# The products that spread the last gate's nine rows, moved from behind the output projection to ahead of the first gather

### What does this kernel compute?

```python
mod = silu(c) @ w_ada + b_ada                         # 1 prompt row, 8 sample rows
sh_a, sc_a, gt_a, sh_m, sc_m, gt_m = split(mod, 6)
...                                                   # token mixer
x = x + gt_a * (concat(y_pool, y_rwkv) @ w_out)       # output projection and its gate
h2 = rmsnorm(x) * norm2_g * (1 + sc_m) + sh_m
...                                                   # router: 2 of 16 experts for each token
ff = moe(h2)                                          # silu(h2 @ w_gate) * (h2 @ w_up) @ w_down
x = x + gt_m * ff                                     # the last gate
y = rmsnorm(x) * final_g
```

### What does the change do?

The eight products stand behind the last transposes of the rows (`rows_back`) and ahead of the first gather. ACT alone copies their results, behind its copies of the rows. The first product waits for all twelve of those copies, and the gather for all eight copies of the gate. The nine rows lie in partitions 64 to 72 of `x2`'s third tile, which the tokens do not use, and the products read those nine partitions alone instead of 128 partitions with zeros. The products use six banks of PSUM in turn instead of five. The waits of the transposes for the gate's banks go.

```diff
-    gtr = mg[:, :, :].rearrange("p k t -> p (k t)")[:, 0:D]
     hot = mt("hot", [P, 2, P])
+    gate9 = slice(C, C + NC9)
+    gtr = x2[gate9, 2, :]
...
-    GB = (7, 0, 1, 2, 3)
+    GB = (0, 1, 2, 3, 4, 5)
...
-            own(nc.gpsimd.memset(gtr[:, :], 0.0))
...
-            own(nc.gpsimd.memset(hot[0:1, 0, :], 1.0))
+            own(nc.gpsimd.memset(hot[C:C + 1, 0, :], 1.0))
...                                     # TensorE
-            pe.wait_ge(p_own, 2)
-            for q in range(8):
-                if q >= 5:
-                    pe.wait_ge((gm_ev, gm_ev2)[(q - 5) % 2], (q - 5) // 2 + 1)
-                nc.tensor.matmul(PS[:, GB[q % 5], :], hot[:, q // 4, :], gtr[:, 512 * (q % 4):512 * (q % 4) + 512],
-                                 start=True, stop=True).then_inc(t_gm, 1)
-
             pe.wait_ge(xn_ok, 3)
             for kp in range(8):
-                if kp == 2:
-                    pe.wait_ge(gm_ev2, 2)
-                elif kp == 3:
-                    pe.wait_ge(gm_ev, 3)
-                elif kp == 4:
-                    pe.wait_ge(gm_ev2, 3)
-                    pe.wait_ge(gm_ev, 4)
-                elif kp == 5:
-                    pe.wait_ge(gm_ev2, 4)
-                elif kp == 6:
+                if kp == 6:
                     pe.wait_ge(h_ev, 1)
...
             for q in range(8, 12):
                 rows_back(q)
+            for q in range(8):
+                pe.wait_ge(hb_ev, (6 + GB[q] if GB[q] else 12) if q < 6 else 12)
+                if q >= 6:
+                    pe.wait_ge(gm_ev, q - 5)
+                nc.tensor.matmul(PS[:, GB[q % 6], :], hot[gate9, q // 4, :], gtr[:, 512 * (q % 4):512 * (q % 4) + 512],
+                                 start=True, stop=True).then_inc(t_gm, 1)
             pe.wait_ge(hb_ev, 12)
+            pe.wait_ge(gm_ev, 8)
             gather(pe, 0)
...                                     # ACT
-            def gates(q):
-                act.wait_ge(t_gm, q + 1)
-                nc.scalar.copy(gtm[:, q // 4, 512 * (q % 4):512 * (q % 4) + 512], PS[:, GB[q % 5], :]).then_inc(gm_ev, 1)
-
-            for q in (0, 2):
-                gates(q)
             act.wait_ge(sd_ok, 1)
             nc.scalar.activation(ssq[:, 4:7], ssq[:, 0:3], ACT.Sqrt, bias=eps[:, 0:1], scale=1.0 / D).then_inc(ss_ok, 1)
             act.wait_ge(sd_ok, 2)
             nc.scalar.activation(h2[:, 1, :], x2[:, 1, :], ACT.Copy, scale=ssq[:, 5:6]).then_inc(xn_ok, 1)
-            for q in (4, 6):
-                gates(q)
...
                 nc.scalar.copy(h2[0:n, i, 512 * c:512 * c + 512], PS[0:n, 1 + q % 6, :]).then_inc(hb_ev, 1)
+            for q in range(8):
+                act.wait_ge(t_gm, q + 1)
+                nc.scalar.copy(gtm[:, q // 4, 512 * (q % 4):512 * (q % 4) + 512], PS[:, GB[q % 6], :]).then_inc(gm_ev, 1)
...                                     # VectorE
-            for q in (1, 3):
-                gates(q)
             ve.wait_ge(p_own, 1)
             ve.wait_ge(ss_ok, 4)
...
-            for q in (5, 7):
-                gates(q)
```

More of the change, by code:

```diff
@@ L1421, in phase_mix @@
      rt_ev, t_lg, lg_ok, sc_ok, t_hb, hb_ev, ch_ok, t_pos, be_ok, k_own, a_own, s_fg, s_fin, y_out, t_gt, gt_ev,
-     t_gm, gm_ev, gm_ev2, rz, gs_ok, h_ev2, hs_ev, t_sh, sh_ev) = (
+     t_gm, gm_ev, rz, gs_ok, h_ev2, hs_ev, t_sh, sh_ev) = (
         sem("m_" + n) for n in ("s_x s_br s_rt o_own p_own t_mix u_wo gated t_back x2_ok ss_ok sd_ok xn_ok t_h h_ev "
                                 "hm_ok t_rt rt_ev t_lg lg_ok sc_ok t_hb hb_ev ch_ok t_pos be_ok k_own a_own s_fg "
-                                "s_fin y_out t_gt gt_ev t_gm gm_ev gm_ev2 rz gs_ok h_ev2 hs_ev t_sh sh_ev").split())
+                                "s_fin y_out t_gt gt_ev t_gm gm_ev rz gs_ok h_ev2 hs_ev t_sh sh_ev").split())
     (pick_ok, t_pk, xs_ev, t_xt, xt_ev, act_ev, up_ev, gu_ok, t_at, at_ev, dn_ev, pw_ok, t_pw, pw_ev, t_sc, sc_ev,
@@ L1557, in _ @@
             own(nc.gpsimd.memset(hot[:, :, :], 0.0))
-            own(nc.gpsimd.memset(hot[0:1, 0, :], 1.0))
-            own(nc.gpsimd.affine_select(out=hot[:, 1, 0:C], in_=ones[:, 0:C], compare_op=ALU.is_ge, fill=0.0, base=8,
+            own(nc.gpsimd.memset(hot[C:C + 1, 0, :], 1.0))
+            own(nc.gpsimd.affine_select(out=hot[C:P, 1, 0:C], in_=ones[C:P, 0:C], compare_op=ALU.is_ge, fill=0.0, base=8,
                                         pattern=[[1, C]], channel_multiplier=-8))
-            own(nc.gpsimd.affine_select(out=hot[:, 1, 0:C], in_=hot[:, 1, 0:C], compare_op=ALU.is_ge, fill=0.0, base=-1,
-                                        pattern=[[-1, C]], channel_multiplier=8))
+            own(nc.gpsimd.affine_select(out=hot[C:P, 1, 0:C], in_=hot[C:P, 1, 0:C], compare_op=ALU.is_ge, fill=0.0,
+                                        base=-1, pattern=[[-1, C]], channel_multiplier=8))
             own(nc.gpsimd.memset(lower[:, :, :], 0.0))
@@ L1711, in _ @@
             act.wait_ge(p_own, 1)
-            nc.scalar.copy(gtr[0:NC9, :], PS[0:NC9, 4:8, :].rearrange("p c n -> p (c n)")).then_inc(gt_ev, 1)
+            nc.scalar.copy(gtr[:, :], PS[0:NC9, 4:8, :].rearrange("p c n -> p (c n)")).then_inc(gt_ev, 1)
             for h, (first, last) in enumerate(((0, 16), (16, 27))):
@@ L1796, in _ @@
             ve.sem_inc(gs_ok, 1)
[L1797 to L1800, removed]
             def turned(kp):
```

### What does the profiler show before the change?

How to read it: one execution, slowest core, us unless ns; L and a number is a source line. 1 busy time by engine, 2 the same in 40 slices (tenths; PEclk the granted TensorE clock), 3 DMA queues, 4 the chain that set the end, 5 groups by cost and what they waited for, 6 DMA issues and landing times.

```text
span 1835.6 us, 27859 instructions
## 1 busy us (share of the span) xinstructions
PE 1733.9 (94%) x11137; PEld 923.1 (50%) x11137; DVE 526.8 (29%) x1224; ACT 326.3 (18%) x696; POOL 307.6 (17%) x475
## 2 busy tenths in 40 slices
PE   4789999999999999998989999999999999999996
PEld 1357666666666666764433543534535345353342
DVE  1225145545655451115102112012111121111204
ACT  2001123323333231004100100010101101011003
POOL 0020012202222011000101304013031040220401
PEclk9899999999999999998999999999999999999998
DMA  9985278656776565830799999999999999999993
GB/s 305 406 311 153 73 216 252 199 178 222 219 239 205 182 190 147 292 108 28 320 428 428 427 427 428 428 428 421 429 429 428 428 425 430 428 428 428 428 428 135
DMA packets 173848, 573.95 MB, mean 313 GB/s; under 512 B 11811, under 2 KB 103293, under 8 KB 148227
## 3 DMA queue, kind: packets, MB, share of 16 engines
q1 hardware_dynamic: 169582, 563.93, 79.1%
q0 software_dynamic: 3040, 5.90, 1.1%
q10 hardware_dynamic: 1175, 3.40, 0.7%
HBM read 567.78 MB, written 5.65 MB: 312 GB/s over the span
## 4 chain that ended last, share of the span: by engine, by line
PE 43%; DMA 7%; ACT 1%; issue 0%; DVE 0%; SPq 0%; DVEq 0%; ACTq 0%
PE PS L2014 19%; PE PS L2047 12%; DMA ring<-in_w_up 7%; PE PS L1450 5%; PE PS L2001 4%; PE PS L1991 1%; PE PS L2037 1%; PE PS L2072 1%; ACT xs L2082 0%; DVE x L2189 0%; ACT xs L2081 0%; SPq L1439 0%; DVE x L2207 0%; DVEq L1936 0%; ACT ysb L2099 0%
## 5 line engine op out<-in xcount | busy, mean ns | idle before, releaser
L2014 PE MATMUL PS<-ring,xt 128*64 128x512 f32 x2048 | 493.7, 605 | 26.2 <-DMA ring<-in_w_up 25.4
L2014 PEld LDWEIGHTS PS<-ring,xt 128*64 128x64 f32 x2048 | 194.1, 138 | 292.1 <-issue 251.3
L2047 PE MATMUL PS<-ring,att 128*64 128x512 f32 x1024 | 227.5, 593 | 0.0
L770 PE MATMUL PS<-ring 128*64 128x320 f32 (+1 forms) x1134 | 218.5, 436 | 3.5 <-DMA ring<-in_w_in 2.8
L2247 POOL TENSOR_TENSOR x<-x,tmp 128x512 f32<-128x512 f32 (+1 forms) x84 | 106.3, 1265 | 600.1 <-DVE tmp L2142 600.1
L2047 PEld LDWEIGHTS PS<-ring,att 128*64 128x64 f32 x1024 | 116.8, 137 | 95.6 <-issue 58.3
L2153 DVE TENSOR_TENSOR sgt<-sgt,PS 64x1024 f32<-64x1024 f32 x16 | 19.4, 1213 | 426.2 <-ACT sgt L2088 426.2
L2142 DVE TENSOR_TENSOR tmp<-PS,catT 128x512 f32<-128x512 f32 (+1 forms) x84 | 57.9, 689 | 277.4 <-PE PS L2001 277.4
L770 PEld LDWEIGHTS PS<-ring 128*64 128x64 f32 (+1 forms) x1134 | 96.3, 148 | 45.3 <-issue 10.7
L2088 ACT ACTIVATE sgt<-PS 64x1024 f32<-64x1024 f32 x16 | 16.3, 1017 | 538.3 <-PE PS L2014 538.3
L1450 PE MATMUL PS<-h,pick 128*64 128x512 f32 x408 | 107.6, 603 | 2.5 <-DVE pick L1462 2.5
(11 more groups left out here) (476 smaller groups left out, 1845.5 us busy)
## 6 DMA issues: line engine op xcount, KB each, us to landing
ring<-in_w_up SPq DMA_DIRECT2D x64, 2048.0 KB, 16.3
ring<-in_w_gate SPq DMA_DIRECT2D x64, 2048.0 KB, 12.5
ring<-in_w_down SPq DMA_DIRECT2D x64, 2048.0 KB, 15.8
ring<-in_w_ada SPq DMA_DIRECT2D x43, 2048.0 KB, 11.0
ring<-in_w_in SPq DMA_DIRECT2D x28, 1024.0 KB, 8.2
ring<-in_w_out SPq DMA_DIRECT2D x16, 1024.0 KB, 9.8
catT<-in_w_ada SPq DMA_DIRECT2D x5, 2048.0 KB, 11.5
ring<-in_w_in SPq DMA_DIRECT2D x1, 3072.0 KB, 20.6
```

Of the source, the lines that this page charges most:

```text
L770: m = nc.tensor.matmul(PS[r, j, 0:T], wbuf[:, j, k, r], hT[:, k, :], start=(k == 0), stop=(k == KT - 1), skip_group_check=True)
L2014: m = nc.tensor.matmul(PS[C * g:C * g + C, c, :], xt[:, 4 * q + k, :], unit(2 * q + g, FE)[:, k, 512 * c:512 * c + 512], start=(q == 0 and ...
L2047: m = nc.tensor.matmul(PS[C * (c % 2):C * (c % 2) + C, 4 + c // 2, :], att[:, 2 * q + k, :], unit(u, D)[:, k, 512 * c:512 * c + 512], star ...
```

### What were the times without the change?

| | |
|---|---|
| time, median of 3 runs (lowest to highest) | 1835.69 us (1834.87 to 1836.92) |
| the profiled execution: its own time, span | 1837.43 us, 1835.6 us |
| TensorE (PE) busy, share of the span | 1733.9 us, 94% |
| VectorE (DVE) busy | 526.8 us, 29% |
| ACT busy | 326.3 us, 18% |
| DMA rate in the slice 780 to 826 us | 108 GB/s |
| DMA rate in the slice 826 to 872 us | 28 GB/s |
| DMA rate in the slice 872 to 918 us | 320 GB/s |
| DMA rate in the later slices but the last | 421 to 430 GB/s |

### Did it help?

Run time went up by 0.89%.

The changed kernel took 1850.59 us (median of 4 runs) beside 1835.28 us for the kernel before: 15.3 us more, ratio 1.0089 (95% interval 1.0073 to 1.0105). Timed a second time on another chip it took 1851.90 beside 1834.53 us: 17.4 us more, ratio 1.0093 (1.0075 to 1.0111). The direction was forecast, the size was not: 1842.2 us was predicted, with 1839.2 to 1846.5 as the range. One execution of a faster kernel in the experiments (the last one there) took 2576.08 us at a granted clock of 0.653 over its span, where its other eleven had 0.979 to 0.985; it is left out of that kernel's time.

The account below looks back on a forecast made before the run. From the first gather to the end, the prediction took the experts' weight stream to bound the kernel. Its terms, 5.9 + 1.0 - 0.4 = +6.5 us, gave 1842.2 us, with a range of 1839.2 to 1846.5 us.

Parts of the forecast that it names:

- a later first gather moves the end one for one: From first gather to end: a delay of the first gather should reach the end almost one for one.
- The price of the position, +5.9 us: Behind the rows' last copy: products and last gate copy let the gather start at about 867.1 instead of 861.22 us.
- 1.0 us lost, 0.4 saved: Front: 1.0 us lost as idle TensorE's clock may fall sooner; 0.4 us saved without ACT's two copies before the square root.
- Eight products take about 7.0 us: Late products ahead of the first gather: about 7.0 us on TensorE, 7.42 us less the pause.
- slow nine-row products as a risk of up to +4 us: Late products: with nine rows each they may run slowly themselves, up to +4 us.
- products ahead of the gather may keep the clock up for it, worth up to 1.9 us: First gather: took 7.95 us, 6.04 in the steady part; products ahead may give back some of 1.9 us.

Follow-up runs that it names:

- a faster kernel in the experiments (the last one there): Kernel before, front products in eight banks, no gate copies by ACT ahead of the square root, idle products in two routing pauses: 1829.92 beside 1834.95 us.

### Why was the prediction right in direction and wrong in size?

The changed kernel is 15.3 us slower (17.4 us in a second comparison), where 6.5 us were forecast. The main cause is TensorE's clock, lost twice: in the front (the wait for the normalised rows, which the eight products used to fill and the change leaves empty), and in the late products, which read nine partitions. With the late products over 128 partitions the kernel was 10.2 us slower than before, and with eight idle products in the old place as well only 4.3 us.

Step by step, with a second trace of the kernel before (1832.11 us) beside the trace after; in both the last transposes of the output projection begin at 822.3 us:

| | before, second trace | after | what it adds |
|---|---|---|---|
| first transpose of the normalised rows | 831.64 us | 831.07 us | -0.6 us |
| transposes, to the router's first product | 9.2 us | 14.6 us | +5.4 us |
| router's first product to the first gather; after, to the first late product | 14.9 us | 13.7 us | -1.2 us |
| late products, to the first gather | none | 12.2 us | +12.2 us |
| first gather | 6.25 us | 8.29 us | +2.0 us |

These add up to 17.8 us; the two executions differ by 18.1 us. Of the 17.8 us, 11.7 are the clock: 5.4 in the transposes, 11.45 - 7.13 = 4.3 in the products (7.13 us is what they took over 128 partitions) and 2.0 in the gather. The other 6.1 us are the later place, less what the earlier transposes save.

- **That a later first gather moves the end one for one was right.** From the issue of the second weight load that waits behind the first gather to the end of the span it was 951.9 to 954.4 us in all fourteen traces, while that issue moved between 874.3 and 895.8 us.
- **The price of the position, +5.9 us, was about right.** Over 128 partitions the late products added 10.2 - 4.0 = 6.2 us to the kernel without any, and 4.3 + 3.6 = 7.9 us where idle products filled the front (4.3 us slower than before with the late products, 3.6 us faster without); the eight took 7.13 us, against 7.0 estimated.
- **"1.0 us lost, 0.4 saved" for the front was the first term that failed.** The prediction took off 0.4 us because ACT no longer copies two gates ahead of the square root, and added 1.0 us for a clock that falls sooner in an idle TensorE. The saving is there: the transposes wait 0.5 to 0.6 us less. But leaving the products out altogether made the kernel 4.0 us slower, and filling their old place with idle products saved 5.9 to 8.1 us in three pairs of kernels. The estimate came from a single trace of the kernel before, in which the clock happened to fall during the transposes anyway (0.51 from 835 to 845 us); beside that trace the changed kernel's transposes took only 14.6 - 13.0 = 1.6 us longer. That was the exception: with the front filled over 128 partitions the clock fell in the transposes in this one of seven traces and stayed at 1.00 in six, the second trace of the kernel before among them. With an empty front it was at half from the first transpose in all six traces, and sixteen threes of transposes took 0.91 instead of 0.57 us each: 16 x 0.34 = 5.4 us.
- **"Eight products take about 7.0 us" was the second.** Over nine partitions they took 11.45 us. The first six or so of their sixteen instructions came every 0.43 us, then the clock fell to 1.2 GHz, and they came every 0.85 us, with TensorE busy throughout. It was no after-effect of the clock lost in the front: with the front filled and the transposes at full clock the nine-row products still took 11.6 us. Nor was it the late place: in the old place nine partitions took 9.97 instead of 7.42 us and made the kernel before 7.1 us slower. The prediction named slow nine-row products as a risk of up to +4 us, which is what it cost, and left it out of the sum.
- **That products ahead of the gather may keep the clock up for it, worth up to 1.9 us, was named and left out of the sum.** The nine-row products did the opposite: the gather behind them began at half clock and took 8.29 us. Behind products over 128 or 96 partitions it took 6.25 us, but it took 6.25 us in the second trace of the kernel before as well, and in the kernel without products; that products ahead of it help it is not shown.

The Trainium skill, page "TensorE: Matmul & The Clock Gate", in its table "Why this matters for your kernels", says that a product over 32 rows takes as long as one over 128. At equal clock the traces agree: at the start of the nine-row products an instruction took 0.43 us, as over 128 partitions. But the sixteen together took 11.45 instead of 7.13 us, since the clock fell among them; for such a row the measurement decides.

The same page, section "Part 4: PE-mode transpose", says that the full clock does not engage for transposes. The traces agree in part: behind an empty front the clock stayed at half through 14.6 us of unbroken transposes. But where they began at full clock they kept it for all 9.2 us in six of seven traces and lost it after about 2.7 us in one. And in the second trace of the kernel before, the clock stood at 0.50 from 851 to 854 us, in the transposes that turn the rows back, and was at 0.95 from 854 to 855 us, while TensorE had done nothing but transposes since 851.5 us.

Not settled: why a kernel with the front filled, and with neither late products nor gate copies, was 3.6 us faster than the kernel before (ratio 0.9987, 0.9975 to 0.9999, just clear of no difference), when the traces show only 0.5 us of it, in the transposes that start earlier. Executions of the kernel before in which the clock falls in the transposes could explain it; no run counted them. Why the clock falls over nine and 64 partitions and not over 96 stays open too.

### What carries over to other kernels?

Work that TensorE does while it waits may be paid back behind it: before moving it away, look at the granted clock of the next stage, and in more than one trace, since the clock may fall in one execution and not in the next. A product whose zeros are cut off was no shorter here at equal clock (0.43 us an instruction over nine partitions and over 128), and it can cost the clock; keep all partitions in a long row of products, or put it where it delays nothing. Of the two places tried in this kernel the front was the better one. A kernel that keeps the products there, takes ACT's two copies away from ahead of the normalisation, gives the products eight banks and fills two later pauses with idle products took 1829.92 us beside 1834.95 (ratio 0.9975, 0.9964 to 0.9987); how much of that each part gives was not measured.

### What did the runs show of the hardware that was not expected?

- Sixteen matmuls of 512 columns, back to back, took 7.13 us over 128 and over 96 partitions, with the clock at 2.4 GHz, and 11.80 us over 64 and 11.45 us over nine, with a fall to 1.2 GHz in between. All but nine rows held zeros or met zero weights in each case; over 128 and 96 partitions, 64 of them held the tokens' rows. In the old place, where all rows but nine held zeros, the same matmuls over 128 partitions took 7.42 us, a pause within, at a clock of 1.00, and over nine 9.97 us, so that there zeros in the added partitions did no harm.
- Leaving out eight products made the kernel 4.0 us slower; adding eight idle ones to that kernel made it 7.6 us faster (+4.0 against -3.6, on two chips).
